# Three of the twelve low parts of each expert's weights move from VectorE to GpSimd

### What is the reference?

```python
def expert_block(args):
    xblk, ex = args
    hid = jax.nn.silu(xblk @ w_gate[ex]) * (xblk @ w_up[ex])
    return hid @ w_down[ex]
...
yb = lax.map(expert_block, (xb, blk_e)).reshape(R, D)
y = jnp.zeros((N + 1, D), jnp.float32).at[row_tok].add(yb.astype(jnp.float32) * row_w[:, None])[:N]
```

### Which lines change?

Units 3, 6 and 9 of each expert get their low parts from GpSimd, with a semaphore of their own; VectorE skips them. TensorE waits on the semaphore of the engine that made the unit, and SyncE waits on both before it loads over a part. GpSimd does the three between the scatter of the x block and that of the m block.

```diff
--- before.py
+++ after.py
@@ -1762,6 +1762,8 @@
         consts_in = m.sem("consts_in")
         w_hi = m.sem("w_hi")
         w_lo = m.sem("w_lo")
+        w_lo_pool = m.sem("w_lo_pool")
+        read_by_dve = m.sem("read_by_dve")
         passed = m.sem("passed")
         lists_in = m.sem("lists_in")
         picked = m.sem("picked")
@@ -1810,6 +1812,17 @@
 
             return eng.value_load(counts[0:1, bass.ds(e + NE, 1)], min_val=1, max_val=NE)
 
+
+        POOL_UNITS = (3, 6, 9)
+        DVE_UNITS = tuple(i for i in range(U) if i not in POOL_UNITS)
+
+        def wait_w_lo(eng, e, i):
+
+            if i in POOL_UNITS:
+                wait(eng, w_lo_pool, len(POOL_UNITS) * e + POOL_UNITS.index(i) + 1)
+            else:
+                wait(eng, w_lo, len(DVE_UNITS) * e + DVE_UNITS.index(i) + 1)
+
         def is_last(e):
             return isinstance(e, int) and e == NE - 1
 
@@ -1827,6 +1840,15 @@
                 run_m(e, s)
             loop(eng, one)
 
+        def unit(i):
+
+            if i < 8:
+                half, c = i // 4, 2 * (i % 4)
+                cs, cols = slice(c, c + 2), slice(half * FE // 2, (half + 1) * FE // 2)
+                return gu_hi[:, cs, half, :, :], gu_lo[:, cs, half, :, :], raw_gu[:, cs, :, cols], (c // 4, 32)
+            c = i - 8
+            return d_hi[:, c, :], d_lo[:, c, :], raw_d[:, c, :], (2 + c // 2, 16)
+
         @block.sync
         def _(sp):
             sp.dma_start(ident[:, :], ident_in).then_inc(consts_in, 16)
@@ -1835,7 +1857,12 @@
 
             def load(e, s, k):
                 if not (isinstance(e, int) and e == 0):
-                    raw.load(sp, e, lambda part: sp.wait_ge(w_lo, U * e - U + 6 + 2 * part))
+                    def read(part):
+                        last = 5 + 2 * part
+                        wait_w_lo(sp, e - 1, max(i for i in DVE_UNITS if i <= last))
+                        sp.sem_inc(read_by_dve, 1)
+                        wait_w_lo(sp, e - 1, max(i for i in POOL_UNITS if i <= last))
+                    raw.load(sp, e, read)
             loop(sp, load)
 
         @block.gpsimd
@@ -1859,6 +1886,11 @@
                 pool.sem_inc(passed, 1)
                 pool.indirect_dma_start(out=y_out, out_offset=bass.IndirectOffsetOnAxis(ap=rows_out[:, s, B.number:B.number + 1], axis=0),
                                         in_=B.y[:, :], in_offset=None, compute_op=ALU.add).then_inc(B.stored, 16)
+
+            def split_lo(e, i):
+                hi, lo, raw, _ = unit(i)
+                pool.wait_ge(w_hi, U * e + i + 1)
+                pool.tensor_tensor(lo, raw, hi.bitcast(F32), ALU.subtract).then_inc(w_lo_pool, 1)
 
             def step(e, s, k):
 
@@ -1881,6 +1913,9 @@
                     scatter(X, e, s)
                     pool.wait_ge(X.stored, 16 * x_blocks(pool, e))
                 pool.sem_inc(X.y_free, 1)
+                if not is_last(e):
+                    for i in POOL_UNITS:
+                        split_lo(e + 1, i)
                 scatter(M, e, s)
 
             pool.wait_ge(consts_in, 32)
@@ -1889,17 +1924,10 @@
             gather(M, 0)
             with pool.If(has_x(0)):
                 gather(X, 0)
+            for i in POOL_UNITS:
+                split_lo(0, i)
             loop(pool, step)
             pool.wait_ge(M.stored, 16 * NE)
-
-        def unit(i):
-
-            if i < 8:
-                half, c = i // 4, 2 * (i % 4)
-                cs, cols = slice(c, c + 2), slice(half * FE // 2, (half + 1) * FE // 2)
-                return gu_hi[:, cs, half, :, :], gu_lo[:, cs, half, :, :], raw_gu[:, cs, :, cols], (c // 4, 32)
-            c = i - 8
-            return d_hi[:, c, :], d_lo[:, c, :], raw_d[:, c, :], (2 + c // 2, 16)
 
         @block.tensor
         def _(pe):
@@ -1912,7 +1940,7 @@
 
             def gate_up(B, e, i):
                 half = i // 4
-                wait(pe, w_lo, U * e + i + 1)
+                wait_w_lo(pe, e, i)
                 for c in (2 * (i % 4), 2 * (i % 4) + 1):
                     for n, (part, w) in enumerate(((0, gu_hi), (0, gu_lo), (1, gu_hi))):
                         last = pe.matmul(ps_gu[:, half, :, :].rearrange("p a n -> p (a n)"), B.xT[:, part, c, :],
@@ -2061,6 +2089,8 @@
         @block.vector
         def _(dve):
             def split_lo(e, i):
+                if i in POOL_UNITS:
+                    return
                 hi, lo, raw, _ = unit(i)
                 dve.wait_ge(w_hi, U * e + i + 1)
                 dve.tensor_tensor(lo, raw, hi.bitcast(F32), ALU.subtract).then_inc(w_lo, 1)
```

### Where does the old version spend its time?

The page is one execution under the profiler, slowest core; times in us unless marked ns, Lnnn a source line. Parts: engine busy times, 40 slices in busy tenths (PEclk is TensorE's granted clock), DMA queues, the critical chain, the costliest instruction groups (busy, mean ns, idle before and its releaser), DMA issues. The chain is left out here.

```text
span 2917.3 us, 39880 instructions
## 1 busy us (share of the span) xinstructions
PE 2521.2 (86%) x13479; PEld 2153.0 (74%) x13480; DVE 1266.7 (43%) x1733; ACT 1016.2 (35%) x1671; POOL 376.2 (13%) x463
## 2 busy tenths in 40 slices
PE   3499999996999999995999995037999999898996
PEld 3499999995888888884788884025777777676775
DVE  5244420012433352213444452446666665557562
ACT  5211111122332242322222221045556565556562
POOL 1100000000121121100000000221211221112120
PEclk6699999997999999997999997569999999999998
DMA  8777766665746565545444443348867886768682
GB/s 305 271 271 259 255 229 210 231 253 204 273 168 210 159 221 169 197 155 177 163 147 147 154 143 118 125 155 292 292 216 263 282 274 221 266 223 312 223 276 68
DMA packets 234972, 625.58 MB, mean 214 GB/s; under 512 B 34342, under 2 KB 77550, under 8 KB 218566
## 3 DMA queue, kind: packets, MB, share of 16 engines
q1 hardware_dynamic: 194278, 487.23, 47.7%
q0 software_dynamic: 34832, 131.22, 14.1%
q10 hardware_dynamic: 5776, 5.98, 0.6%
HBM read 505.41 MB, written 155.00 MB: 226 GB/s over the span
## 5 line engine op out<-in xcount | busy, mean ns | idle before, releaser
L526 PE MATMUL proj_acc<-proj_w_hi,proj_xs 128*128 128x384 f32 (+1 forms) x2176 | 441.3, 323 | 37.2 <-DMA proj_xs<-xT 37.2
L2066 DVE TENSOR_TENSOR moe_gu_lo<-raw_gu,moe_gu_hi 128x1024 fp32r<-128x1024 f32 x256 | 305.6, 1221 | 224.2 <-ACT moe_gu_hi L1987 222.8
L526 PEld LDWEIGHTS proj_acc<-proj_w_hi,proj_xs 128*128 128x128 f32 x2176 | 366.2, 189 | 37.6 <-issue 37.6
L849 PE MATMUL attn_gate_ps<-attn_w_hi,attn_xs 128*128 128x512 f32 x1088 | 372.6, 414 | 8.6 <-DVE attn_w_lo L966 8.0
L1918 PE MATMUL moe_gu<-moe_gu_hi,moe_xT_m 128*128 128x512 f32 x1024 | 347.5, 412 | 28.5 <-DVEq L2100 18.9
L1987 ACT ACTIVATE moe_gu_hi<-raw_gu 128x1024 fp32r<-128x1024 f32 x256 | 263.9, 1054 | 167.1 <-DMA raw_gu<-w_up 77.2
L526 PE MATMUL proj_acc<-proj_w_lo,proj_xs 128*128 128x384 f32 (+1 forms) x1088 | 262.5, 322 | 0.0
L1918 PEld LDWEIGHTS moe_gu<-moe_gu_hi,moe_xT_m 128*128 128x128 f32 x1024 | 200.3, 196 | 82.6 <-DVE moe_d_lo L2066 24.9
L849 PEld LDWEIGHTS attn_gate_ps<-attn_w_hi,attn_xs 128*128 128x128 f32 x1088 | 206.4, 194 | 51.7 <-issue 9.7
L849 PE MATMUL attn_gate_ps<-attn_w_lo,attn_xs 128*128 128x512 f32 x544 | 224.9, 413 | 0.0
L1918 PE MATMUL moe_gu<-moe_gu_lo,moe_xT_m 128*128 128x512 f32 x512 | 208.1, 406 | 0.0
(11 more groups left out here) (264 smaller groups left out, 3866.6 us busy)
## 6 DMA issues: line engine op xcount, KB each, us to landing
proj_xs<-xT SPq DMA_DIRECT2D x68, 1024.0 KB, 5.7
raw_gu<-w_gate SPq DMA_DIRECT2D x64, 1024.0 KB, 5.3
raw_gu<-w_up SPq DMA_DIRECT2D x64, 1024.0 KB, 8.4
raw_d<-w_down SPq DMA_DIRECT2D x64, 1024.0 KB, 13.1
attn_xs<-xT SPq DMA_DIRECT2D x34, 1024.0 KB, 5.1
xT<-norm_split POOLq DMA_DIRECT2D x17, 1024.0 KB, 5.0
proj_w_raw<-w_in POOLq DMA_DIRECT2D x24, 384.0 KB, 7.2
norm_xin<-x SPq DMA_DIRECT2D x17, 512.0 KB, 5.5
```

Of the source, the lines that this page charges most:

```text
L526: last = pe.matmul(acc[:, q, b, 0:nb], xs[:, q, xp, c, :], w[:, c, b * nb:(b + 1) * nb], start=(c == 0 and i == 0), stop=(c == KC - 1 and ...
L849: last = pe.matmul(ps_gate[:, half, :], xs[:, tile % 2, part, c, :], w[:, half, c, :], start=(i % PER == 0), stop=(i % PER == PER - 1))
L2066: dve.tensor_tensor(lo, raw, hi.bitcast(F32), ALU.subtract).then_inc(w_lo, 1)
```

### How fast was the old version?

| | |
|---|---|
| time, median of three | 2923.65 us |
| profiled execution | 2918.84 us, span 2917.3 us |
| granted TensorE clock, mean | 0.93 |
| PE busy | 2521.2 us (86%) |
| DVE busy | 1266.7 us (43%) |
| ACT busy | 1016.2 us (35%) |
| POOL busy | 376.2 us (13%) |
| low parts of gate and up on DVE, 256 | 305.6 us, 1221 ns each |
| low parts of down on DVE, 128 | 150.7 us, 1219 ns each |
| high parts of gate and up on ACT, 256 | 263.9 us, 1054 ns each |

### What happened to the run time?

Run time went up by 0.95%.

After the change the kernel takes 2950.12 us, the median of four runs (2949.72 to 2953.25), beside 2922.49 us before, also of four. The ratio is 1.0095, with a 95% interval of 1.0077 to 1.0112: slower by 0.95%, about 28 us. The profiled execution has a span of 2948.2 us, and its mean granted TensorE clock is 0.923 where it was 0.930.

A forecast was written before the change was run, and what follows sets the result against it. TensorE was taken as nearly always busy in the expert stage, with gaps in 17 short runs awaiting weights. Gain about 0 from relieving VectorE and 11 us lost to the later gather gave 2934 us, 8 in 10 between 2915 and 2954.

The forecast's parts named there:

- Unit 6 on GpSimd ends with VectorE's unit 7, so the weights land when they did: Second half of up weights, short runs: GpSimd's unit 6 takes about 2.39 us, ending with unit 7; load time unchanged.
- the long experts have slack: Experts with a second block: no loss; the scatter of their second block lands just in time for unit 3.
- The 18.9 us return in the later wait: gain about 0: Short runs: TensorE's 14 starting waits on VectorE (18.9 us) vanish, but the later weight wait (54.8 us) grows equally.
- The scatter and the gather move, and the short runs lose 8 to 17 us, taken as 11: GpSimd's unit 9 delays scatter and next gather 0.7 to 1.3 us; TensorE loses 0.5 to 1 us per short run.

### Why was the prediction right in direction and range, and wrong in its cause?

The prediction said 2934 us, within 2915 to 2954, and slower as the likeliest case; the kernel took 2950.12 us, slower by 0.95% (0.77 to 1.12%). That the time fell inside the range was luck: the working holds nothing of the cost that was paid. One of its steps failed outright, one failed as a total though not where it was argued, and a third carried a cost that wasn't the one paid. (A short run is that of an expert that has one block of tokens only; it comes right behind another first block, and has least time for its weights. The profiled execution of the kernel before has sixteen that can be compared; three of them were long because a load of weights landed late, and the thirteen others are the ones spoken of below.)

**The main cause, which the prediction didn't have.** GpSimd's subtractions stop VectorE's, and the other way round; this is called the exclusion here. A low part on VectorE that meets one on GpSimd, both operands of each in SBUF, took 2.58 us in place of 1.22, because the one that comes second hardly advances until the other is done: VectorE's started 1.52 us before GpSimd's end and finished 1.08 us after it. With GpSimd writing 2.24 us of zeros per unit in the same places instead of subtracting, and waited for as before, VectorE's low parts were back at 1.22 us and the kernel took 2917.46 us, 0.18% below the kernel before (interval from 0.40% below to 0.04% above). The difference to the change, 1.13% or 33 us, is the price of the exclusion. With as many subtractions on a spare tile beside the unchanged kernel, awaited by no one, a like loss was there, 1.28%.

The Trainium skill, "SBUF — State Buffer", section "Who interferes with whom", has this as a rule: a VectorE instruction with two SBUF inputs contends with a GpSimd instruction that reads SBUF, not with one that only writes it, while one with at most one SBUF input does not contend. The traces agree on all three points: 2.58 us against a reading GpSimd, 1.22 us against a writing one, and 1.21 us for the tokens' low part, which has one operand in PSUM.

**"Unit 6 on GpSimd ends with VectorE's unit 7, so the weights land when they did": failed.** GpSimd did end nearly in time: in the run looked at it was done at 2326.64 us, 0.30 us after the point where a unit 7 of 1.22 us would have ended. But VectorE's unit 7, which had been taken for fixed, ended at 2327.72. The load that needs both went out 0.90 us after the previous run's result copy began, not 0.41 us before it, and the up weights came 0.8 us later in the run. The same late unit 7 held up the tokens' low part of the next second block: 15 runs started about 1 us late, and the second blocks took 15.6 us more in all. The prediction had put no cost at all on the experts with a second block ("the long experts have slack"); about half of the loss was there (15.6 of the 30.3 us by which the stage's runs grew). With unit 6 alone given back to VectorE those runs were as short as before (263.7 us beside 265.1) and the kernel was 0.46% slower, not 0.95%.

**"The 18.9 us return in the later wait: gain about 0": failed for the kernel, by 0.53%, but nearly held in the short runs it spoke of.** The step said that TensorE's wait at the start of short runs ends with VectorE's relief, and that its later wait in the same run, for the up weights, grows by as much. With GpSimd passing its signals and doing no arithmetic, the kernel was 0.53% faster than before, about 15 us. Yet in the thirteen short runs the first wait fell by 0.86 us on average, the later one grew by 0.53, and a lower clock of TensorE behind the later gap added 0.56: 304.3 us in all, beside 302.3 before. What the profiled execution gained in the stage (12.1 us) lay elsewhere: 2.9 us in the second blocks, which the prediction had left out, and 11.2 us in the three long ones, as a load landed late in one of them only. Whether the relief or chance did that stays open. In the kernel after, the first wait shrank by as much (0.83 us on average in the thirteen) and the later one grew by 1.63, two thirds of which come with the subtractions.

**The scatter and the gather move, and the short runs lose 8 to 17 us, taken as 11: right where nothing collides, not seen in the change.** The scatter did start later (3.0 us behind the result's copy, not 2.0), and the gather behind it by more than the 0.7 to 1.3 us that had been worked out (7.1 us behind the copy, not 5.4). Where GpSimd only wrote, this cost showed nearly in the forecast size: 0.35%, some 10 us, over GpSimd idle, with a wait of TensorE for the gather of 7.4 us; with unit 6 given back that wait was 10.6 us. In the kernel after, no matmul waited for the gather, as TensorE was already late there from the later weights and the lower clock. So the term of 11 us paid for nothing that shows in the change, and the cost that filled its place was the exclusion's.

**A part of the loss is TensorE's clock, on which the prediction had put nothing.** Before, TensorE idled twice in a short run, in the run looked at for 1.11 and 2.17 us; after, for 0.34 and 3.62 us, and behind the longer gap the granted clock was 0.64 on average over 4.7 us (1.00 before). The stretch that holds this gap and the matmuls of units 6 and 7 took 7.02 us, not 5.47. Before, 7 of the 16 short runs showed such a fall of the clock, after, all 16. It accounts for about 1.4 of the 2.1 us by which the thirteen grew on average. It isn't the exclusion's alone: with GpSimd idle 12 of the 16 showed it, with GpSimd only writing 14.

### What carries over to other kernels?

Before work is moved from VectorE to GpSimd, count what both would do at the same moment: if both read SBUF, and VectorE with two operands, then as here (2.58 us in place of 1.22) their times nearly add and don't overlap, and the engine that was relieved may become later than it was. What decides isn't the busy share (43% here) but which of VectorE's remaining instructions stands in the way of the next engine, here unit 7, behind which stood a load and the tokens' low part. A GpSimd operation that only writes did VectorE no harm, nor was VectorE's subtraction from PSUM held up, so such work is the kind to pair. And before a sum of waits is compared between two traces, look whether a few of them are of another kind: three late loads held 23.2 of the 54.8 us of the later wait before the change, and hid that with GpSimd idle this wait had grown in the other runs.

### What did the runs show of the hardware that had not been expected?

- The exclusion goes both ways and leaves next to no sharing. VectorE's low part ended 1.08 us after GpSimd's did, 0.14 us less than one takes alone, though the two overlapped for 1.52 us; and GpSimd's subtraction that overlapped one of VectorE's for 0.66 us took 2.93 us in place of 2.42.
- GpSimd writes 2560 float32 per partition in 2.24 us, and subtracts 1024 from 1024 in 2.4 us.
- Three of the sixteen short runs of the kernel before waited 8.2 to 9.7 us for the up weights where the others waited 2.6 to 4.8. One such was seen with GpSimd idle, none after the change. What makes that load late wasn't followed; it may be one reason why executions of the kernel before spread from 2909.77 to 2937.68 us.
- In the kernel before, TensorE's clock fell in one short run with gaps of 1.12 and 2.11 us (0.76 on average between the sigmoids) and stayed at 1.00 in another with gaps of 1.11 and 2.17 us, so the length of the gaps alone doesn't tell whether it falls.
